# Two transformer blocks on one core: order of head steps, bias stores and mixer sums

### What is the reference?

```python
def conv_module(u, conv_w, conv_b, ln_g, ln_b):
    a, gt = jnp.split(u, 2, axis=-1)
    h = a * jax.nn.sigmoid(gt)
    h = causal_dwconv(h, conv_w, conv_b)
    return jax.nn.silu(layernorm(h, ln_g, ln_b))
...
def token_mixer(h, w_in_l, rel_bias, sink_l, pe_k, pe_v, w1k, w2k, w1v, w2v, mix_g, w_out_l):
    proj = h @ w_in_l
...
    outs = [rmsnorm_2(_seq(o), mix_g[i]) for i, o in enumerate((o_a, o_b, o_c, o_d))]
    return jnp.concatenate(outs, axis=-1) @ w_out_l
...
    # banded_attention, for mixers a, b and part of d
    bias = tab.astype(jnp.float32)[:, :, t5_bucket(jnp.asarray(rel * dist_scale))]
    s = jnp.einsum('bhgnqd,bhnkd->bhgnqk', qb, kb).astype(jnp.float32) * SCALE + bias[None, :, :, None]
```

### What does the change do?

- glu tiles: the gate is computed as tanh of half the sum, plus one, where it was a sigmoid; both halves of a tile are halved as they leave PSUM. VectorE does the tick of the first half tile before it splits the weights.
- bias rows are loaded one tile sooner, in both blocks.
- the 8 MB store of the bias rows becomes four stores of 2 MB, at the old place and at tiles 8, 16 and 22 of phase "two", each with a semaphore of its own.
- a mixer's sums of squares move from the end of tile 38, 41, 44 or 49 to the middle of the next tile. TensorE waits for the variance before it writes the bank again. VectorE does the variance and the tick ahead of the weight split there.
- in output tiles VectorE does the tick of the second half before it adds the tile.

The diff below leaves out the new names at the head of the file, which give the rows and tiles of the four stores (rows of ticks 0, 8, 32 and 40, eight rows each); `join(src, dst, scale)` stands in the kernel before and is `dst = src * scale + dst`, one instruction on VectorE.

```diff
@@ -308,6 +308,10 @@
     return [u for u in range(end) if tick_half(u) == 2 * n + half]
 
+
+STORED_FOR = [0, 8, 32, 40]
+STORED_ROWS = [SECOND_UNITS[u]["row"] for u in STORED_FOR]
+STORED_AT = {8: 1, 16: 2, 22: 3}
 
...
@@ -446,6 +450,7 @@
         W = {n: sem(n) for n in names}
         pieces_landed = [[sem(f"piece{k}_{p}_landed") for p in range(4)] for k in range(2)]
+        bias_rows_stored = [sem(f"bias_rows_stored{i}") for i in range(4)]
         bias_landed = [sem(f"bias_landed{i}") for i in range(2)]
@@ -602,9 +607,9 @@
             for n in range(4, 24):
                 load_tile(Tile(BASE["glu"] + n))
-                if n == 6:
+                if n == 5:
                     sp.wait_ge(W["masks_set"], 1)
-                for u in local_ticks(n - 6, 0, len(LOCAL_UNITS)) + local_ticks(n - 6, 1, len(LOCAL_UNITS)):
+                for u in local_ticks(n - 5, 0, len(LOCAL_UNITS)) + local_ticks(n - 5, 1, len(LOCAL_UNITS)):
                     load_bias(LOCAL_UNITS, u, 4, SC1)
@@ -635,9 +640,9 @@
             for n in range(len(SECOND)):
                 load_tile(Tile(BASE["two"] + n))
-                for u in ticks_at(n - 6, 0, N_UNITS) + ticks_at(n - 6, 1, N_UNITS):
-                    if u == 0:
-                        sp.wait_ge(W["bias_rows_stored"], 16)
+                for u in ticks_at(n - 5, 0, N_UNITS) + ticks_at(n - 5, 1, N_UNITS):
+                    if u in STORED_FOR:
+                        sp.wait_ge(bias_rows_stored[STORED_FOR.index(u)], 16)
                     load_bias(SECOND_UNITS, u, 20, SC2)
@@ -905,10 +910,11 @@
                 if n % 2 == 0:
                     act.wait_ge(W["conv_in"], n // 2 + 1)
-                nc.scalar.activation(pool[:, GLU + n % 4, :], lower_sums(t), ACT.Copy).then_inc(W["lower_copied"], 1)
+                nc.scalar.activation(pool[:, GLU + n % 4, :], lower_sums(t), ACT.Copy, scale=0.5)\
+                    .then_inc(W["lower_copied"], 1)
                 if n % 2 == 0:
                     act.wait_ge(emptied["D"], t.emptied("D"))
-                    nc.scalar.activation(pool[:, GLU + n % 4, :], pool[:, GLU + n % 4, :], ACT.Sigmoid)\
+                    nc.scalar.activation(pool[:, GLU + n % 4, :], pool[:, GLU + n % 4, :], ACT.Tanh)\
                         .then_inc(W["glu_done"], 1)
@@ -1097,8 +1103,14 @@
             hi_shifted("norm1", PRE, mod[:, 0:16])
             act.wait_ge(W["bias_rows_copied"], 1)
-            act.dma_start(fbias_d, flat(ROWS, 2)[0:32, :].unsqueeze(1).to_broadcast([32, P, 512]))\
-                .then_inc(W["bias_rows_stored"], 16)
+
+            def store_rows(i):
+
+                r = STORED_ROWS[i]
+                act.dma_start(fbias_d[r:r + 8], flat(ROWS, 2)[r:r + 8, :].unsqueeze(1).to_broadcast([8, P, 512]))\
+                    .then_inc(bias_rows_stored[i], 16)
+
+            store_rows(0)
             act.wait_ge(L["gd"], 16)
@@ -1132,8 +1144,13 @@
                 if n == 2:
                     cmp_hi(0)
+                if n in STORED_AT:
+                    store_rows(STORED_AT[n])
                 if t.k + AHEAD < BASE["moe"]:
                     split(t + AHEAD)
+                if n == SECOND.index(("rows", K2 + 4, 1.0)):
+                    for stored in bias_rows_stored:
+                        act.wait_ge(stored, 16)
                 for m in "bdac":
@@ -1622,7 +1639,7 @@
                 return sum(x.get("part") in (None, 2) for x in units[:u])
 
-            def attend(units, at, scratch, q0, k0, v0, outs, ticks=None):
+            def attend(units, at, scratch, q0, k0, v0, outs, ticks=None, root_of=()):
                 n = len(units)
@@ -1664,6 +1681,8 @@
                         unit, slot = units[v], (at + v) % 2
                         pe.wait_ge(W["probs_copied"], at + v + 1)
+                        for root in root_of:
+                            pe.wait_ge(W["variance_ready"], root + 1)
                         part = unit.get("part")
@@ -1930,13 +1949,13 @@
             def second_ticks(n, half):
 
-                for m in "bdac":
-                    if n == MIX_STEP[m] + 1 and half == 0:
-                        pe.wait_ge(W["variance_ready"], NORM_AT["mix" + m] + 1)
+                root_of = [NORM_AT["mix" + m] for m in "bdac" if n == MIX_STEP[m] + 1]
                 for u in ticks_at(n, half, N_UNITS + 4):
                     if u in (0, 4, 8, 32, 40):
                         pe.wait_ge(emptied["A"], OWN[:BASE["two"] + {0: 9, 4: 12, 8: 18, 32: 30, 40: 42}[u]].count("A"))
-                    attend(SECOND_UNITS, 20, SC2, Q2, K2, V2, 20, [u])
+                    attend(SECOND_UNITS, 20, SC2, Q2, K2, V2, 20, [u], root_of)
+                for at in root_of:
+                    pe.wait_ge(W["variance_ready"], at + 1)
 
@@ -1953,6 +1972,9 @@
                     gelu_turned(n // 7)
                 second_half(n, 0)
+                for m in "bdac":
+                    if n == MIX_STEP[m] + 1:
+                        mix_sums(m)
                 second_ticks(n, 0)
@@ -1967,9 +1989,6 @@
                     pe.wait_ge(W["gd_ready"], 1)
                     pe.wait_ge(W["cmp_ready"], 2)
-                for m in "bdac":
-                    if n == MIX_STEP[m]:
-                        mix_sums(m)
             def logits(part):
@@ -2564,16 +2583,16 @@
             for n in range(2 * HC):
                 t = Tile(BASE["glu"] + n)
+                attend(LOCAL_UNITS, 4, SC1, Q, local_ticks(n, 0, 20))
                 lo(t + AHEAD)
-                attend(LOCAL_UNITS, 4, SC1, Q, local_ticks(n, 0, 20))
                 dve.wait_ge(W["lower_copied"], 3 * HC + n + 1)
                 glu = pool[:, GLU + n % 4, :]
-                nc.vector.tensor_tensor(glu, psT[:, t.k % 2, 0:S], glu, ALU.add).then_inc(emptied["D"], 1)
+                join(psT[:, t.k % 2, 0:S], glu, 0.5)
                 if n % 2:
                     dve.wait_ge(emptied["D"], t.emptied("D"))
                     dve.wait_ge(W["glu_done"], n // 2 + 1)
-                    nc.vector.tensor_tensor(hp[:, n // 2, PAD:PAD + S], pool[:, GLU + n % 4 - 1, :],
-                                            pool[:, GLU + n % 4, :], ALU.mult).then_inc(W["conv_in"], 1)
+                    nc.vector.scalar_tensor_tensor(hp[:, n // 2, PAD:PAD + S], pool[:, GLU + n % 4 - 1, :], 1.0,
+                                                   pool[:, GLU + n % 4, :], ALU.add, ALU.mult).then_inc(W["conv_in"], 1)
                 attend(LOCAL_UNITS, 4, SC1, Q, local_ticks(n, 1, 20))
@@ -2932,17 +2951,19 @@
             for n, (kind, what, x) in enumerate(SECOND):
                 t = Tile(BASE["two"] + n)
-                for m in "bdac":
-                    if n == MIX_STEP[m] + 1:
-                        mix_variance(m)
+                behind_sums = [m for m in "bdac" if n == MIX_STEP[m] + 1]
+                for m in behind_sums:
+                    mix_variance(m)
+                    attend(SECOND_UNITS, 20, SC2, Q2, ticks_at(n, 0, N_UNITS + 4))
                 if t.k + AHEAD < BASE["moe"]:
                     lo(t + AHEAD)
+                for m in behind_sums:
+                    mix_normed(m)
                 for m in "bdac":
-                    if n == MIX_STEP[m] + 1:
-                        mix_normed(m)
                     if n == MIX_STEP[m] + 2:
                         mix_lo(m)
-                attend(SECOND_UNITS, 20, SC2, Q2, ticks_at(n, 0, N_UNITS + 4))
+                if not behind_sums:
+                    attend(SECOND_UNITS, 20, SC2, Q2, ticks_at(n, 0, N_UNITS + 4))
                 if n == 11:
@@ -2952,6 +2973,7 @@
                                                    ALU.mult, ALU.mult).then_inc(W["carried"], 1)
                 if kind == "out":
+                    attend(SECOND_UNITS, 20, SC2, Q2, ticks_at(n, 1, N_UNITS + 4))
                     final_tile = n == len(SECOND) - 1
@@ -2994,7 +3016,8 @@
                     dve.wait_ge(L["sinks"], 16 * SMALL_LOADS)
                     dve.wait_ge(W["gd_ready"], 1)
-                attend(SECOND_UNITS, 20, SC2, Q2, ticks_at(n, 1, N_UNITS + 4))
+                if kind != "out":
+                    attend(SECOND_UNITS, 20, SC2, Q2, ticks_at(n, 1, N_UNITS + 4))
             dve.wait_ge(W["router_sums"], 1)
```

More of the change, by code:

```diff
@@ L435, in build @@
                  "silu_done", "pairs_read", "hidden_hi", "hidden_lo", "last_hidden_hi", "last_hidden_lo", "ada_done", "bias_rows", "bias_rows_copied",
-                 "bias_rows_stored", "gd_hi", "gd_lo", "gd_sums", "gd_sigmoid", "gd_turned", "gd_ready", "cmp_in", "cmp_hi", "cmp_lo",
+                 "gd_hi", "gd_lo", "gd_sums", "gd_sigmoid", "gd_turned", "gd_ready", "cmp_in", "cmp_hi", "cmp_lo",
                  "cmp_gelu", "cmp_tanh", "cmp_gelu_turned", "cmp_gelu_copied", "cmp_out", "cmp_ready", "cv_silu", "router_ready",
```

### Where does the old version spend its time?

How to read it: one execution, slowest core, us unless ns; L and a number is a source line. 1 busy time by engine, 2 the same in 40 slices (tenths; PEclk the granted TensorE clock), 3 DMA queues, 4 the chain that set the end, 5 groups by cost and what they waited for, 6 DMA issues and landing times.

```text
span 2826.7 us, 44088 instructions
## 1 busy us (share of the span) xinstructions
PE 2780.3 (98%) x17138; PEld 2475.2 (88%) x17138; DVE 2201.0 (78%) x2756; ACT 1517.1 (54%) x1743; POOL 160.7 (6%) x227
## 2 busy tenths in 40 slices
PE   9999999999999999999999999999999999999998
PEld 9888888888888999999999989999898888787886
DVE  6875459999986899999999875555766777797887
ACT  5544564445655544444444464555545555566666
POOL 4000010000101000000000020111110000000000
PEclk9999999999999999999999999999999999999999
DMA  8765445555455688877888738444315777789985
GB/s 306 272 273 182 170 154 180 192 193 191 181 209 193 249 332 324 331 312 313 327 326 325 269 119 302 174 161 160 139 64 209 268 297 269 281 314 346 338 339 227
DMA packets 116107, 693.22 MB, mean 245 GB/s; under 512 B 14160, under 2 KB 27712, under 8 KB 35200
## 3 DMA queue, kind: packets, MB, share of 16 engines
q1 hardware_dynamic: 110384, 675.34, 63.4%
q10 hardware_dynamic: 4544, 11.00, 1.2%
q0 software_dynamic: 1040, 4.98, 0.5%
HBM read 680.79 MB, written 10.49 MB: 245 GB/s over the span
## 4 chain that ended last, share of the span: by engine, by line
PE 83%; DVE 8%; ACT 4%; issue 3%; DMA 2%; SPq 0%; POOL 0%; DVEq 0%; ACTq 0%; POOLq 0%
PE psT L1445 12%; PE psT L1432 9%; PE psT L1419 6%; PE psT L1420 6%; PE psT L1421 6%; PE psT L1450 6%; PE psT L1433 4%; DVE w_lo L2310 3%; PE psT L1562 3%; ACT w_hi L686 2%; PE psT L2076 2%; PE psT L2077 2%; PE psT L2078 2%; DMA raw<-tiles_dram 2%; PE psT L1564 2%
## 5 line engine op out<-in xcount | busy, mean ns | idle before, releaser
L2310 DVE TENSOR_TENSOR w_lo<-raw,w_hi 128x2048 fp32r<-128x2048 f32 x530 | 1214.4, 2298 | 331.8 <-ACT w_hi L686 328.4
L686 ACT ACTIVATE w_hi<-raw 128x2048 fp32r<-128x2048 f32 x530 | 1009.1, 1910 | 361.0 <-PE psT L1421 122.7
L1432 PE MATMUL psT<-a_both,w_hi 128*128 128x512 f32 x1440 | 507.7, 397 | 0.8 <-DVE pool L2528 0.8
L1445 PE MATMUL psT<-a_both,w_hi 128*128 128x512 f32 x1504 | 472.8, 396 | 0.8 <-DVE pool L2662 0.8
L1433 PE MATMUL psT<-a_both,w_lo 128*128 128x256 f32 x1440 | 401.4, 279 | 0.0
L1450 PEld LDWEIGHTS psT<-a_both,w_lo 128*128 128x128 f32 x1504 | 282.5, 188 | 66.8
L1432 PEld LDWEIGHTS psT<-a_both,w_hi 128*128 128x128 f32 x1440 | 270.9, 188 | 63.5 <-issue 1.1
L1450 PE MATMUL psT<-a_both,w_lo 128*128 128x256 f32 x1504 | 295.4, 278 | 0.0
L1433 PEld LDWEIGHTS psT<-a_both,w_lo 128*128 128x128 f32 x1440 | 271.9, 189 | 0.3
L1419 PE MATMUL psT<-a_both,w_hi 128*128 128x256 f32 x784 | 226.7, 289 | 4.9 <-DVE a_both L2381 2.4
L1445 PEld LDWEIGHTS psT<-a_both,w_hi 128*128 128x128 f32 x1504 | 229.1, 189 | 1.2 <-issue 1.1
(11 more groups left out here) (470 smaller groups left out, 5118.6 us busy)
## 6 DMA issues: line engine op xcount, KB each, us to landing
raw<-tiles_dram SPq DMA_DIRECT2D x531, 1024.0 KB, 5.5
pool<-ada_tiles_dram SPq DMA_DIRECT2D x96, 1024.0 KB, 4.9
bias_rows_dram<-pool ACTq DMA_DIRECT2D x1, 8192.0 KB, 56.8
pool<-bias_rows_dram SPq DMA_DIRECT2D x40, 128.0 KB, 4.4
raw<-tiles_dram SPq DMA_DIRECT2D x12, 256.0 KB, 6.8
pool<-bias_rows_dram SPq DMA_DIRECT2D x40, 64.0 KB, 4.5
pool<-x_dram ACTq DMA_DIRECT2D x1, 2048.0 KB, 11.6
pool<-crow_dram POOLq DMA_DIRECT2D x2, 1024.0 KB, 8.0
```

What stands on the lines that cost most here:

```text
L686: nc.scalar.activation(w_hi[:, t.k % SPL, :], raw[:, t.k % RAW, :], ACT.Copy).then_inc(hi_done, 1)
L1432: nc.tensor.matmul(dst.rearrange("p (h s) -> p h s", h=2), wh, a_both[:, :, a, :], start=first, stop=False)
L1445: nc.tensor.matmul(dst, w_hi[:, t.k % SPL, k * P:k * P + P], a_both[:, :, (k + at) % DC, :], start=k == 0, stop=False)
L2310: nc.vector.tensor_tensor(w_lo[:, t.k % SPL, :], raw[:, t.k % RAW, :], w_hi[:, t.k % SPL, :].bitcast(F32), ALU.subtract).then_inc(lo_done, 1)
```

### How long did it take before?

| | |
|---|---|
| time, median of 3 runs | 2824.34 us (2824.07 to 2828.66) |
| profiled execution | 2828.57 us, span 2826.7 us |
| TensorE busy | 2780.3 us, 98% |
| VectorE busy | 2201.0 us, 78% |
| ScalarE busy | 1517.1 us, 54% |
| TensorE clock granted, mean | 0.996 |
| the store of the bias rows | 8192 KB, 56.8 us to landing, issued at 1690.4 us |
| one weight tile | 1024 KB, 5.5 us to landing (median) |

### What happened to the run time?

Run time went up by 1.2%.

| | before | after |
|---|---|---|
| median | 2826.5 us (6 runs, 2823.45 to 2833.46) | 2862.26 us (6 runs, 2860.65 to 2864.93) |
| ratio, 95% interval | | 1.0118 [1.0106, 1.0131] |
| profiled span | 2826.7 us | 2861.8 us |
| TensorE clock, mean | 0.996 | 0.991 |

The rows of after that answer to the earlier trace rows, the waits of TensorE over the whole span (us in total, times, longest us). The changed kernel's L1700 is L1681 of before, L1872 is L1853.

A forecast was written before the change was run, and what follows sets the result against it. TensorE, busy 98% of the span, was taken to bound the kernel. Waits of 5.8 + 3.9 + 4.3 us plus 5.0 us of clock loss gave 19.0 us; about two thirds, 13 us, was counted: 2811 us, range 2804 to 2820.

The forecast's parts named there:

- a first store of 2 MB should mostly end: Compression tiles: TensorE's 3.9 us wait for the GELU, behind a late weight tile during the 8 MB store, should mostly go.
- later stores meet weight tiles: One of four reasons given for winning about two thirds, 13 us, of 19.0 us; no size of its own.
- new waits: VectorE waiting for mixer's sums, TensorE for the variance read, later stores meeting weight tiles; they take part of the 19.0 us.
- the four waits of TensorE: Gated-convolution tiles: 5.8 us waiting for VectorE to copy a head out of PSUM should go by turning VectorE's order round.
- the clock drop: After the longer stops TensorE's granted clock shows 0.67, 0.83 and 0.66; 5.0 us lost in all could go.
- the waits of 4.3 us: Mixers' sums: TensorE's waits of 2.2 us for squares and 2.1 us for head copies could go.
- The way to the slower side: Held weight split stops TensorE about 4 us at each of four mixers, clock drop 1.7 us behind each; about 2833 us.
- the 13 us that the prediction counted on: Whole kernel: about two thirds of the 19.0 us that could go in waits and clock loss.

### Why was the prediction wrong?

**The outcome and its cause.** The forecast was 2811 us; measured were 2862.26 us against 2826.5 us before. The main cause is the form of the four stores of bias rows, each 2 MB from SBUF to DRAM, which replace one store of 8 MB. Each reads eight neighbouring SBUF partitions, 128 times each. A 2 KB packet of such a store took 0.241 us where one of the single 32-row store took 0.106 us, so that 2 MB needed 42 to 46 us, where the single store needed 55 us for 8 MB, and 1 MB weight tiles under way at the same time landed after 18.1 us instead of 9.9 us. VectorE then waited 38.8 us for bias rows, and the phase behind the first store lost 39.7 us. With the same four stores at the same places, but each reading every fourth partition, packets took 0.084 us, a store 15 to 18 us, and the kernel 2820.68 us, ratio to before 0.9968 [0.9954, 0.9981]. (Its heads read the biases of other heads; work and bytes were the same.) With one store again it took 2822.98 us, 0.9983 [0.9971, 0.9994].

**Two effects, one of them decisive.** Rows set how many packets are in flight: 8 with eight rows, up to 16 with 16 or 32. Which partitions are read sets how much a store moves: alone a store moved 51 GB/s from eight neighbours, 101 to 105 from 16, 203 to 217 from 32, and 205 from eight that lie four apart. That sets how long a packet takes. The stores of eight spread rows had 8 packets in flight and were fast; two stores of 16 neighbouring rows had 14 to 16 in flight, packets of 0.246 us in the second of them, and left the kernel at 2836.7 us. On the first effect the Trainium skill, page DMA: Bandwidth & Descriptors, section on why a DMA increments its semaphore by 16, says that a transfer uses the largest number of engines, at most 16, that divides the slowest dimension of both sides; the packets in flight agree. On the second, its page SBUF — State Buffer, section on the DMA port swizzle, says that bits 2 to 4 and 6 of the partition number choose one of 16 ports of about 27.2 GB/s, so that four neighbours share one. An estimate by that page is 38.5 us for 2 MB from eight neighbours (two ports) and also for 4 MB from sixteen (four ports); the runs show 42 to 46 and 44 to 45 us, up to a fifth more, and agree that the two take about the same. For eight rows four apart (eight ports) the estimate by that page is 9.6 us; the runs show 15 to 18 us beside other transfers, and at the 205 GB/s of a store alone 2 MB take 10.2 us. That the cause lies on the side of SBUF is argued from this and not isolated: with the partitions the rows' places in DRAM moved as well, from 256 KB to 1 MB apart. Against DRAM speaks that the kernel's output, also 2 MB in one piece, is written in stores of 256 KB that land after 2.4 us, at least 109 GB/s.

**The step that failed: "a first store of 2 MB should mostly end" the wait for the GELU.** Before the change TensorE waited 3.9 us for the GELU while the 8 MB store was under way, and the prediction counted on a quarter of the bytes to clear the way. The wait went from 3.9 to 9.6 us, and TensorE worked 1.45 us from 1710 to 1720 us, where it had worked 6.06. The first store had a quarter of the bytes and took 46 us where the whole had taken 55. With the rows spread, or with one store, the wait was 2.3 us.

**The step that was mis-sized: "later stores meet weight tiles".** It was named, and counted within 6 us of new waits together with three others. It is the larger part of the miss: of the 39.7 us that the phase behind the first store lost, TensorE stood 18.56 us from 1800 to 1900 us alone, where the third 2 MB store and most of the fourth lie, and its clock was 0.89 there, after 1.00.

**What was right.** In the gated-convolution tiles the prediction had the four waits of TensorE, 5.8 us in all, and the clock drop behind them go, and they did: from 300 to 430 us TensorE is busy 130.00 us, after 124.18. At the mixers' sums the waits of 4.3 us are gone and 2.3 us of waits for head copies stand in that part instead. The way to the slower side that was named was that VectorE waits for a mixer's sums, its next weight split comes late, and TensorE stops about 4 us at each of the four mixers. VectorE did wait, 15.4 us in four waits where it had been 10.0 us in three, but TensorE stopped for it only 0.5 us in all. The slowdown came in another part of the kernel.

**The size of the gain that was left.** The waits of TensorE that were counted on are 14.0 us (5.8 at the head copies, 3.9 at the GELU, 4.3 at the mixers' sums). Of these 9.4 us are gone in the kernel with spread rows (2.3 us at the GELU and 2.3 us at head copies remain). Its ratio to before means a gain of 9 us, between 5 and 13. So the 13 us that the prediction counted on are the upper edge of what is there even with fast stores.

**What stays open.** The four stores put alone into the kernel before gave 2897.5 us, 35 us above the whole change. Which of the other parts makes up for some of the loss, the sooner bias loads or another, was not isolated. Whether the slow stores are slow by the SBUF partitions that they read or by the DRAM rows that they write was not tried apart. Whether four staged stores of spread rows beat one store is open too: their ratios to before, 0.9968 [0.9954, 0.9981] and 0.9983 [0.9971, 0.9994], overlap.

### What carries over to other kernels?

Cutting a transfer in parts changes more than its bytes. Look at which partitions each part reads and how many rows it has, and get its time from its own packets (share x engines x stretch / packets) before counting on a quarter of the time. If the source is small and repeated, try to lay its rows on partitions that lie apart. A slow transfer can slow the others under way with it (here 1 MB tiles landed after 18.1 us instead of 9.9), so the price shows in waits for tiles and loads that have nothing to do with it.

### What did the runs show of the hardware that was not expected?

- A packet of 2 KB took about 0.24 us from 8 or 16 neighbouring partitions, 0.106 us from 32, and 0.084 us from 8 that lie four apart (the rows in DRAM lay 256 KB apart in the first three and 1 MB apart in the last).
- Several large stores issued in a row hold the issuing engine: ScalarE stood 95 us in the issue of three stores that moved slowly, and 26 us when they moved quickly.
- While such a store ran, the loading queue was held too. Two small bias loads took 6.14 us to issue (timeline of the loading queue of the changed kernel), where a pair took 0.85 to 2.00 us, mostly 0.91, in the kernel before, whose store was done by then:

```profile
1823.13 6.14 SPq L554 DMA_DIRECT2D pool<-bias_rows_dram  x2
```

- With tanh for the sigmoid of the gate, ScalarE executed 1731 instructions where it had 1743. The difference is 12 loads of tables of 1.28 us each: seven fewer at the gate, six fewer at the exp behind it, and one more at the first step behind these tiles. By itself this was not tried.
